# Warming matmuls in front of the projection, squares of the next keys first on ScalarE, v and low parts on VectorE

### Which function is being tuned?

```python
h = rms_norm(x, norm_mix_pre)
z = h @ w_in                        # 1024 x 1024 @ 1024 x ~3900, float32
z_rwkv, z_dsa = z[..., :RWKV_COLS], z[..., RWKV_COLS:]
# RWKV-7 heads: shift, then per pair of heads
z = z + (z_prev - z) * mu;  r, zw, k, v, za, zg = split(z)
decay = exp(-exp(-softplus(-(w0 + tanh(zw) @ w2)) - 0.5));  a = sigmoid(a0 + za @ a2)
kk = k * k_k;  kk = kk / max(sqrt(sum(kk * kk, head)), 1e-12);  k = k * (1 + (a - 1) * k_a)
y_rwkv = scan(state = state*decay + (state @ -kk)(kk*a) + v k; o = state @ r), group norm, gate
# sparse attention heads: index scores, top 256 keys of each query, softmax over those
y_dsa = dsa_attention(z_dsa, ...)
x = x + rms_norm(concat(y_rwkv, y_dsa) @ w_out, norm_mix_post)
x = x + rms_norm(square(relu(rms_norm(x) @ w_ffn1)) @ w_ffn2, norm_ffn_post)
x = x + rms_norm((p @ w_ple) * sigmoid(rms_norm(x) @ w_ple_gate), norm_ple_post)
```

### What does the change do?

In the projection: eight matmuls of a constant against the first squares stand in front of TensorE's work, the sums of squares of a half of x stand together instead of between the own products, and VectorE makes half of the gained own rows. In the loop over pairs ScalarE squares the keys of pair p+1 before it rounds the next weights, and copies v after the root of the norms. VectorE mixes v with one instruction (GpSimd's addition and one scaling on ScalarE are gone), makes the low parts of eight weight blocks, and multiplies the norm and `K_K` in one instruction. Fewer bits of the search stand in the loop, and two more than before behind the inversion. V is stored last. In the last stage unit 2 is rounded and split inside the first norm, the last gate is done in two pieces, and its sum of squares is VectorE's.

```diff
 BITS = 32
-BITS_BEFORE_BLOCKS = 12
+BITS_BEFORE_BLOCKS = 14
...
                     p = STORE_AT.index(f)
-                    for q in (V_T, A_F, KB0, KB1):
+                    for q in (A_F, KB0, KB1, V_T):
                         sp.wait_ge(*((v_mixed, p + 1) if q == V_T else (factors, p + 1)))
...
-            def first_gates(p):
+            def root_kk(p):
                 act.wait_ge(norms_kk, p + 1)
                 act.activation(norms, ps_a[:, 0:QUARTER], ACT.Sqrt).then_inc(rooted_kk, 1)
+
+            def first_gates(p):
                 act.wait_ge(low_rate, p + 1)
...
                 act.activation(fac[:, V_T, :], zv[:, 0:SEQ], ACT.Copy, scale=pars[:, p, MU_V:MU_V + 1]).then_inc(v_scaled, 1)
-                act.wait_ge(v_scaled, 2 * p + 1)
-                act.activation(zv[:, 1:], zv[:, 1:], ACT.Copy, scale=less[:, p, MU_V:MU_V + 1]).then_inc(v_scaled, 1)
...
             act.activation(sd[:, 0:1], kept.eps[:, :], ACT.Sqrt)
-            act.wait_ge(gain_loaded, 16)
-            for b in range(KB):
-                if b % 2 == 0:
-                    square(1, b)
+            for b in range(0, KB, 2):
+                square(1, b)
+                if b == 0:
+                    act.wait_ge(gain_loaded, 16)
                 gain_own(b)
...
             copy_and_round(PAIR0 + 1)
+            square_kk(0)
             for p in range(PAIRS):
-                square_kk(p)
                 if p:
                     copy_lower(p - 1)
+                root_kk(p)
+                if p:
+                    copy(PAIR0 + 2 * p + 1)
                 first_gates(p)
...
-                act.wait_ge(multiplied, PAIR0 + 2 * p + 4)
-                round_w(PAIR0 + 2 * p + 5)
-                copy(PAIR0 + 2 * p + 3)
+                if p + 1 < PAIRS:
+                    square_kk(p + 1)
+                    round_w(PAIR0 + 2 * p + 5)
             copy_lower(PAIRS - 1)
+            copy_and_round(AK0 + 1)
             for f in range(AK0 + 2, AV0):
...
-            def mix_v(p):
-                v = fac[:, V_T, :]
-                pool.wait_ge(v_scaled, 2 * p + 2)
-                pool.tensor_tensor(v, zv[:, 1:], v, ALU.add).then_inc(v_mixed, 1)
-
             pool.memset(in_rows, 0.0).then_inc(rows_set, 1)
...
                 remainder_w(f)
-            for p in range(PAIRS):
-                remainder_w(PAIR0 + 2 * p + 4)
-                remainder_w(PAIR0 + 2 * p + 5)
-                mix_v(p)
+
+            pool.wait_ge(w_split, PAIR0 + 2 * PAIRS + 4)
             for f in range(PAIR0 + 2 * PAIRS + 4, FULLS):
...
             pe.wait_ge(consts_set, 1)
+
+            pe.wait_ge(other_squared[1], 1)
+            for _ in range(8):
+                pe.matmul(ps_a[:, 0:BVEC], kept.ones[:, :], squares[1][1][:, 0:BVEC], start=True, stop=True)
+            for b in range(KB):
+                sum_squares(1, b)
             wait_own(0)
             for b in range(KB):
-                pe.wait_ge(h_own_ready, b + 1)
+                pe.wait_ge((h_own_ready, other_h_own_ready)[b % 2], b // 2 + 1)
                 last = own_part(0, b)
-                if b == KB - 1:
-                    last.then_inc(own_multiplied, 1)
-                sum_squares(1, b)
+            last.then_inc(own_multiplied, 1)
             multiply_own(1)
...
             multiply_own(3, [(4, spread_bias)])
-            for j in range(4, 7):
+            for j in range(4, 9):
                 multiply_own(j)
-            for n in range(NH):
-                multiply_own(7 + n, [(KB // 2 - 1 + b, functools.partial(sum_squares, 0, KB // 2 * n + b)) for b in range(KB // 2)])
+            for b in range(KB):
+                sum_squares(0, b)
             multiply_own(9)
...
+            def gain_own(b):
+                dve.tensor_scalar(h_own[:, b, :], x_at[:, 1, b, HALF - SHIFTED:], gain[:, b:b + 1], None, ALU.mult).then_inc(other_h_own_ready, 1)
+
             def scale(i, h, b):
...
                 dve.wait_ge(k_mixed, p + 1)
-                dve.tensor_scalar(kk, k, pars[:, p, K_K:K_K + 1], None, ALU.mult).then_inc(kk_ready, 1)
-                dve.wait_ge(kk_ready, p + 1)
+
+            def remainder_w(f):
+                dve.wait_ge(w_rounded, f + 1)
+                dve.wait_ge(w_split, f)
+                dve.tensor_tensor(w_lo[:, f % RING, :], raw_of(f), w_hi[:, f % RING, :].bitcast(F32), ALU.subtract).then_inc(w_split, 1)
+
+            def mix_v(p):
+                v = fac[:, V_T, :]
+                dve.wait_ge(v_scaled, p + 1)
+                dve.scalar_tensor_tensor(v, zv[:, 1:], less[:, p, MU_V:MU_V + 1], v, ALU.mult, ALU.add).then_inc(v_mixed, 1)
...
                 square(1, b)
+                if b == 1:
+                    dve.wait_ge(gain_loaded, 16)
+                gain_own(b)
             invert(0, 1)
-            dve.wait_ge(gain_loaded, 16)
-            dve.wait_ge(h_own_ready, KB)
+            dve.wait_ge(h_own_ready, KB // 2)
+            dve.wait_ge(other_h_own_ready, KB // 2)
             dve.wait_ge(spread, 1)
...
             invert(1, 0)
-            evict_shifted(1, slice(3, QI0))
             dve.wait_ge(spread, 2)
...
                 scale(1, 0, b)
+            evict_shifted(1, slice(3, QI0))
             for b in range(KB):
...
             bits = iter(range(BITS))
-            first_left = 5 * PAIRS - 2
+            first_left = 4 * PAIRS - 2
             for p in range(PAIRS):
...
                 dve.reciprocal(norms, norms).then_inc(kk_inverted, 1)
-                for n in range(3):
+                for n in range(2):
                     find_bit(dve, link, kept, compared, next(bits))
...
                 dve.wait_ge(kk_spread, p + 1)
-                dve.tensor_tensor(kk, kk, ps_w[:, :], ALU.mult).then_inc(kk_normed, 1)
+                dve.scalar_tensor_tensor(kk, k, pars[:, p, K_K:K_K + 1], ps_w[:, :], ALU.mult, ALU.mult).then_inc(kk_normed, 1)
                 dve.wait_ge(kk_normed, p + 1)
...
                 dve.wait_ge(factors, p + 1)
+                remainder_w(PAIR0 + 2 * p + 4)
                 if p + 1 < PAIRS:
                     mix_k(p + 1)
+                mix_v(p)
+                if p + 1 < PAIRS:
                     find_bit(dve, link, kept, compared, next(bits))
                     find_bit(dve, link, kept, compared, next(bits))
+                else:
+                    for n in range(3):
+                        find_bit(dve, link, kept, compared_last, next(bits))
+                remainder_w(PAIR0 + 2 * p + 5)
...
                 round_h(i)
+                round_unit(at["ple", 0, 0] + WR - 1 if i else 2)
                 for n in range(NH):
...
                 take_root(2 * i + 1)
-                if i:
-                    round_unit(at["ple", 0, 0] + WR - 1)
             norm_pair(0, [(tail.mixed, NH + n + 1) for n in range(NH)])
-            round_unit(2)
-            act.wait_ge(p_loaded, 16)
-            act.activation(p_hi[:, :, :], p_raw[:, :, :], ACT.Copy).then_inc(p_rounded, 1)
             for u, (what, j, g) in enumerate(TAIL_UNITS):
-                if what != "ple" and u != LAST_DOWN:
+                if u == 2:
+                    act.wait_ge(p_loaded, 16)
+                    act.activation(p_hi[:, :, :], p_raw[:, :, :], ACT.Copy).then_inc(p_rounded, 1)
+                if what != "ple" and u not in (1, LAST_DOWN):
                     round_unit(u + WR - 1)
...
                     act.activation(sq[:, j % 2, :], up[:, j % 2, :], ACT.Relu, scale=inv[:, 1:2]).then_inc(relued, 1)
+                if u == 1:
+                    round_unit(u + WR - 1)
                 if what == "ple":
                     norm_pair(1, [(multiplied, FFN_ENDS[n] + 1) for n in range(NH)])
-                if what == "gate" and g == 1:
+                if (what, j, g) == ("gate", 0, 1):
                     act.wait_ge(multiplied, u + 1)
...
                     act.activation(gate[:, cut[j]], acc[j], ACT.Sigmoid, scale=inv[:, 3:4]).then_inc(gated, 1)
-                    if j == NH - 1:
-                        act.activation(root[:, 3:4], kept.eps[:, :], ACT.Sqrt)
-                    act.wait_ge(y_ready, j + 1)
+                    act.wait_ge(y_ready, 1)
                     square(4, j, gate[:, cut[j]])
-            take_root(4)
+                if (what, j, g) == ("gate", 1, 1):
+                    act.wait_ge(multiplied, u + 1)
+                    for c in pieces:
+                        act.activation(gate[:, cut[j]][:, c], acc[j][:, c], ACT.Sigmoid, scale=inv[:, 3:4]).then_inc(gated, 1)
+                    act.activation(root[:, 3:4], kept.eps[:, :], ACT.Sqrt)
+            act.wait_ge(means, 4 + 1)
+            act.wait_ge(last_squared, 1)
+            act.activation(root[:, 4:5], sums[:, 4, 1:2], ACT.Sqrt, bias=mean0[:, 4:5], scale=1.0 / D).then_inc(rooted, 1)
...
                 split_unit(at["ple", 0, 0] + WR - 2 if i else 1)
+                split_unit(at["ple", 0, 0] + WR - 1 if i else 2)
                 first_mean(2 * i + 1)
                 invert(2 * i + 1)
```

(35 more changed lines are left out.)

### What did one profiled run look like?

The page is one execution under the profiler, slowest core; times in us unless marked ns, Lnnn a source line. Parts: engine busy times, 40 slices in busy tenths (PEclk is TensorE's granted clock), DMA queues, the critical chain, the costliest instruction groups (busy, mean ns, idle before and its releaser), DMA issues. The chain is left out here.

```text
span 615.9 us, 13848 instructions; the slowest of 8 cores (607.5 to 615.9 us)
## 1 busy us (share of the span) xinstructions
PE 558.4 (91%) x5888; PEld 428.6 (70%) x5888; DVE 425.4 (69%) x765; ACT 288.5 (47%) x403; POOL 77.9 (13%) x74
## 2 busy tenths in 40 slices
PE   0999999997979799999989999999989879999994
PEld 0689885674747568888757778778765458888872
DVE  1098257796868789939546667667735588999975
ACT  2144164675646455110324434443334477787764
POOL 0003311222130404121010011111010000000000
PEclk9999999997979899999999999999999999999998
DMA  8976711015153250770340232433065699999900
GB/s 229 306 235 146 201 36 35 34 35 153 38 156 65 88 128 35 194 259 7 62 137 4 71 126 88 138 139 106 3 221 180 223 325 345 348 346 347 341 32 35
DMA packets 54381, 92.35 MB, mean 150 GB/s; under 512 B 17008, under 2 KB 37552, under 8 KB 49968
## 3 DMA queue, kind: packets, MB, share of 16 engines
q1 hardware_dynamic: 54032, 90.42, 47.0%
q10 hardware_dynamic: 288, 1.05, 0.6%
HBM read 79.39 MB, written 12.06 MB: 148 GB/s over the span
## 5 line engine op out<-in xcount | busy, mean ns | idle before, releaser
L140 PE MATMUL acc<-h_hi,w_hi 128*128 128x512 f32 x224 | 92.9, 415 | 0.0
L141 PE MATMUL acc<-h_hi,w_lo 128*128 128x512 f32 x224 | 89.5, 400 | 0.0
L142 PE MATMUL acc<-h_lo,w_hi 128*128 128x512 f32 x224 | 89.3, 399 | 0.0
L588 POOL TENSOR_TENSOR w_lo<-w_raw,w_hi 128x1024 fp32r<-128x1024 f32 x17 | 45.6, 2680 | 182.7 <-ACT w_hi L421 182.7
L140 PEld LDWEIGHTS acc<-h_hi,w_hi 128*128 128x128 f32 x224 | 43.2, 193 | 19.9 <-issue 11.6
L142 PEld LDWEIGHTS acc<-h_lo,w_hi 128*128 128x128 f32 x224 | 43.3, 194 | 9.6
L141 PEld LDWEIGHTS acc<-h_hi,w_lo 128*128 128x128 f32 x224 | 43.4, 194 | 8.1
L1906 DVE TENSOR_TENSOR w_lo<-x_then_keys_and_values,w_hi 128x2048 fp32r<-128x2048 f32 x15 | 34.1, 2289 | 5.6 <-ACT w_hi L1788 5.6
L630 PE MATMUL acc<-h_own_then_shifted_key,bias_then_factors 128*128 128x128 f32 (+1 forms) x112 | 20.8, 326 | 15.4 <-DMA bias_then_factors<-w_in 15.4
L421 ACT ACTIVATE w_hi<-w_raw 128x1024 fp32r<-128x1024 f32 x17 | 18.0, 1057 | 31.7 <-PE acc L142 31.7
L1788 ACT ACTIVATE w_hi<-x_then_keys_and_values 128x2048 fp32r<-128x2048 f32 x15 | 28.7, 1910 | 4.0 <-PE ps_side_then_acc L142 3.2
(11 more groups left out here) (355 smaller groups left out, 1394.2 us busy)
## 6 DMA issues: line engine op xcount, KB each, us to landing
w_units<-w_units SPq DMA_DIRECT2D x17, 1024.0 KB, 11.3
x_then_keys_and_values<-w_units SPq DMA_DIRECT2D x16, 1024.0 KB, 11.7
w_raw<-w_in SPq DMA_DIRECT2D x23, 512.0 KB, 4.9
rwkv_factors<-bias_then_factors SPq DMA_DIRECT2D x16, 512.0 KB, 5.5
work_then_factors<-rwkv_factors SPq DMA_DIRECT2D x32, 256.0 KB, 3.9
w_units<-w_units SPq DMA_DIRECT2D x8, 512.0 KB, 4.5
x_then_keys_and_values<-w_units SPq DMA_DIRECT2D x8, 512.0 KB, 5.5
bias_then_factors<-w_in SPq DMA_DIRECT2D x7, 512.0 KB, 6.3
```

The costliest lines, as they stand in the source:

```text
L140: pe.matmul(out, a_hi, b_hi, start=first, stop=False)
L141: pe.matmul(out, a_lo, b_hi, start=False, stop=False)
L142: return pe.matmul(out, a_hi, b_lo, start=False, stop=last)
L588: pool.tensor_tensor(w_lo[:, f % RING, :], raw_of(f), w_hi[:, f % RING, :].bitcast(F32), ALU.subtract).then_inc(w_split, 1)
```

### What were the times without the change?

| | before |
|---|---|
| median of 3 runs (lowest to highest) | 618.49 us (617.21 to 632.31) |
| the profiled execution's own time | 617.5 us |
| its span, slowest of 8 cores (all cores) | 615.9 us (607.5 to 615.9) |
| mean granted TensorE clock of the cores | 0.977 to 0.988 |
| TensorE matmuls busy | 558.4 us, 91% |
| VectorE busy | 425.4 us, 69% |
| ScalarE busy | 288.5 us, 47% |
| GpSimd busy | 77.9 us, 13% |

### What did the forecast say?

TensorE was taken to pace the projection between 135 and 220 us, stopping three times for ScalarE's squares. Gains of 15.5 - 2 + 1.5 + 1 + 0.5, about 16.5 us, gave 602 us, range 595 to 610.

### Faster or slower?

Faster: a run takes 3.6% less time than it did.

After the change the kernel took 595.75 us (median of 4 runs, 594.37 to 603.84); beside it, on the same chips, the kernel before took 617.21 to 618.49 us in its undisturbed runs. The ratio is 0.9635, with a 95% interval of 0.9596 to 0.9674: faster by 3.65%, some 22 us.

The account below looks back on a forecast made before the run.

Parts of the forecast that it names:

- the stops: Pair loop: nearly all of TensorE's three waits for ScalarE's squares, with the slow clock behind them, go; 15 to 16 us.
- VectorE's part: End of the projection: mask may end 2 to 3 us after TensorE's last projection product; 2 us subtracted.
- the front: Start of kernel: matmuls up to 25.92 us run at half pace; warming matmuls on the first squares gain 1 to 2 us.
- The clock's part: Behind each of TensorE's three stops: lower clock costs some 1.5 to 2 us more, about 5 us in all.
- the allowance of 2 us for waits that would be left: Pair loop: 2 us taken off the gain from TensorE's three stops, for what is left of them.
- VectorE's load: Projection: eight low parts and four mixes, less four products, add 11 to 12 us to VectorE, which has room in its waits.
- The last stage: Last stage: the earlier unit 2 behind the first norm gives 1 us, the halved last gate half a microsecond.
- The way to the other side: Pair loop: TensorE waits 2 to 3 us per pair for VectorE's low parts; about 612 us; within 2% had chance 0.22.

### Why the prediction held in its time and direction, and where its steps missed

The main cause of the result is that TensorE's three stops in the pair loop went, with the low clock behind them: the stretch from the first to the last sum of squared keys and the one behind it fell from 98.6 and 92.4 us to 82.0 and 90.7, 18.3 of 21.0 us in the mean over the cores. The forecast of 602 us had this step; 595.75 us lies inside its range of 595 to 610, at its lower edge: the terms of the sum were 6 us too low in all (the stops by 2.8, VectorE's part by 2, the front by 1.4), and that the range held by 0.75 us is in part luck.

**The stops (forecast 15 to 16 us, measured 18.3).** The chain that was named holds: TensorE waited for the squares of the keys on ScalarE, these stood behind the copy of z_v, and that behind GpSimd's mix of v. The waits sum to 12.6 us. The clock's part was put at 5 us; with 17 matmuls filled into each stop, and nothing else changed, the kernel took 613.54 us, 0.9905 of before, and 5.7 us less in those two stretches (7.3 us on the three cores where the clock stayed low longer, the slowest among them, and 4.7 us on the other five). What was mis-sized is the allowance of 2 us for waits that would be left: none was. The Trainium skill, TensorE: Matmul & The Clock Gate, Part 1, says that the slow level is the default and that activity releases it. By that rule TensorE pays for a wait twice, and the traces agree: 0.63 us for a recorded matmul behind a stop, 0.40 us behind a filled one.

**Which part of the change did it.** The forecast named the new order and the move to VectorE together. The runs take them apart: with ScalarE's new order alone in the old kernel the stage fell to 82.1 us, and with the old order but v mixed on VectorE it was 82.1 us too. Either is enough. With the order changed, putting the mix of v and the low parts of the loop back on GpSimd in the finished kernel cost nothing (595.36 us).

**VectorE's load (forecast 11 to 12 us more, and 2 us lost at the end of the projection).** This step failed. The added work was as counted (eight low parts, 9.8 us, and four mixes at 1.28 us, less four products), but VectorE got back more. One line of factors fell from 14.3 to 5.5 us and the threshold updates from 15.5 to 7.9 us, as GpSimd's subtractions no longer ran beside them: some 16 us back for about 12 taken on. Most of that comes with the move itself: with the loop's work back on GpSimd and all else as after the change the two stood at 14.3 and 12.0 us, and over 223 us of the projection VectorE was busy for 170.5 us, where it was busy for 167.2 us with that work its own. The mask of the kept scores was ready 6.5 us before TensorE's last projection product, not 2 to 3 us after it. The Trainium skill, SBUF — State Buffer, section Who interferes with whom, says that a VectorE instruction with two SBUF inputs and a GpSimd instruction that reads SBUF exclude each other, one blocked until the other ends. The traces agree: before the change a 128x512 product of VectorE, started at 165.97 us, 0.26 us behind a GpSimd subtraction of 2.61 us, took 2.90 us instead of 0.69. The loss was visible in the trace of before, in one line's mean of 1791 ns beside its twin's 684; counting instructions at their undisturbed length missed it.

**The front (forecast 1 to 2 us by warming, measured 2.9).** The size was near, the mechanism was not. Without the eight warming matmuls the kernel took 596.7 us and reached the index keys at the same 52.05 us, for TensorE then waits for its weights. What gained were the sums of squares: put back between the first own products they cost 2.4 us, and TensorE then ran at half pace from 15.1 to 28.6 us, into the products of the first own weights, where after the change it was at full pace before it began them at 19.0 us. Those of the other half, made together, gained about 2 us, and 1.6 us went to a new wait without a known cause.

**The last stage (forecast 1.5 us, measured 1.5).** No run took its parts apart.

**The way to the other side** (TensorE waiting 2 to 3 us for low parts that stand behind the factors) did not come: no wait for them is in the trace, and the stage is as long with them on GpSimd.

### What carries over to other kernels?

When an engine waits, follow the chain behind the releaser and ask which of its links need stand there at all: here a copy that nobody needed yet stood ahead of the squares that TensorE stood still for, and changing that order alone gave a ratio of 0.9734, where the whole change gave 0.9635. Price a stop of TensorE with the slow stretch behind it; filling the stop with idle matmuls measures that part by itself. Compare the mean duration of twin instructions before counting work for an engine: a twin that is 2.6 times longer tells of a neighbour, and taking the neighbour's work over can make the engine less busy, as here by 3.3 us.

### What did the runs show of the hardware?

The granted clock can be missing where it matters. In the kernel with the sums of squares back between the first own products, PEclk reads 1.00 for 15 to 25 us (length, then busy PE, PEld, DVE, ACT, POOL, PEclk, DMA share, GB/s; core 3):

```profile
15.00:25.00 10.00, 9.89 (x72) 5.43 (x72) 1.36 (x4) 1.52 (x4) 0.00 (x0) 1.00 1.00 327
```

The records of the clock begin only at 28.6 us on that core, so in front of them the pace of the matmuls is what tells the level. Twelve records of one kind of product from either side of that moment:

```profile
25.66 3.01 PE L627 MATMUL acc<-h_own_then_shifted_key,bias_then_factors 128*128 128x132 f32 x12
30.33 1.52 PE L627 MATMUL acc<-h_own_then_shifted_key,bias_then_factors 128*128 128x132 f32 x12
```

So TensorE was at the low level from 15.1 us to about 28.6 us, though it was busy for 9.89 of the 10 us between 15 and 25. The kernel before does the same: its clock records begin at 27.5 us on core 0, so of the twenty matmuls from 25.92 us on, which the prediction took for the fast ones, the first were still slow.

The untouched mixing of the heads differs by up to 6.5 us between cores of one execution (168.1 to 174.6 us after the change); the core that took longest has 5.0 us of waits of up to 1.7 us there that are put down to "issue", the quickest 0.3 us, and their places change from core to core. A difference of 1 or 2 us between two slowest cores therefore says little; the lengths of single stages, averaged over the cores, told the kernels apart.
